# Adding gated expert rows to the residual in memory, in a hybrid S5, RG-LRU and mixture-of-experts block

**Profile.** The page is one execution under the profiler, slowest core; times in us unless marked ns, Lnnn a source line. Parts: engine busy times, 40 slices in busy tenths (PEclk is TensorE's granted clock), DMA queues, the critical chain, the costliest instruction groups (busy, mean ns, idle before and its releaser), DMA issues. The chain is left out here.

```text
span 2816.4 us, 33947 instructions
## 1 busy us (share of the span) xinstructions
PE 2451.8 (87%) x11070; PEld 1989.5 (71%) x11071; DVE 1626.4 (58%) x1856; ACT 1191.2 (42%) x1268; POOL 376.8 (13%) x591
## 2 busy tenths in 40 slices
PE   5999999999999789879887995799999899998850
PEld 4877777877778667767666884678887678786640
DVE  5668657767755555546662214643546765656746
ACT  4566455555555422122211110543445655546622
POOL 3032305131500000000000000100000000100024
PEclk9999999999999899989998996899999999999975
DMA  7474464556465788969976664495667876778749
GB/s 126 145 174 121 127 172 133 162 143 165 130 167 155 218 236 266 273 194 271 293 230 216 198 200 186 174 347 217 225 222 275 330 289 238 280 280 329 288 185 367
DMA packets 493995, 615.82 MB, mean 219 GB/s; under 512 B 52048, under 2 KB 323408, under 8 KB 492368
## 3 DMA queue, kind: packets, MB, share of 16 engines
q1 hardware_dynamic: 451456, 456.51, 52.8%
q10 hardware_dynamic: 30048, 114.83, 10.3%
q0 software_dynamic: 12400, 43.32, 4.7%
HBM read 470.26 MB, written 144.32 MB: 218 GB/s over the span
## 5 line engine op out<-in xcount | busy, mean ns | idle before, releaser
L74 PE MATMUL a_ps<-h_hi,ring_hi 128*128 128x512 f32 x1152 | 460.4, 400 | 4.0 <-DVE h_lo L696 3.7
L76 PE MATMUL a_ps<-h_hi,ring_lo 128*128 128x512 f32 x1152 | 454.9, 395 | 0.0
L75 PE MATMUL a_ps<-h_lo,ring_hi 128*128 128x512 f32 x1152 | 454.6, 395 | 0.0
L124 DVE TENSOR_TENSOR ring_lo<-ring_raw,ring_hi 128x1024 fp32r<-128x1024 f32 x208 | 255.5, 1231 | 254.5 <-ACT ring_hi L117 254.5
L2048 DVE TENSOR_TENSOR w_in_lo<-w_in_raw,w_in_hi 128x2048 fp32r<-128x2048 f32 x128 | 287.5, 2289 | 57.0 <-ACT w_in_hi L1978 57.0
L117 ACT CAST ring_hi<-ring_raw 128x1024 fp32r<-128x1024 f32 x208 | 217.2, 1044 | 210.3 <-PE s_ps_b L76 159.2
L74 PEld LDWEIGHTS a_ps<-h_hi,ring_hi 128*128 128x128 f32 x1152 | 220.7, 192 | 53.7 <-DVE h_lo L696 4.1
L1978 ACT CAST w_in_hi<-w_in_raw 128x2048 fp32r<-128x2048 f32 x128 | 237.5, 1906 | 45.9 <-PEq L1600 27.6
L76 PEld LDWEIGHTS a_ps<-h_hi,ring_lo 128*128 128x128 f32 x1152 | 219.9, 191 | 47.8
L75 PEld LDWEIGHTS a_ps<-h_lo,ring_hi 128*128 128x128 f32 x1152 | 220.4, 191 | 45.6
L74 PE MATMUL e_ps_g<-w_in_hi,e_xt_hi 128*128 (+1 forms) x384 | 161.6, 421 | 54.2 <-DVE w_in_lo L2048 42.5
(11 more groups left out here) (383 smaller groups left out, 4644.9 us busy)
## 6 DMA issues: line engine op xcount, KB each, us to landing
ring_raw<-in_w_in_dram SPq DMA_DIRECT2D x144, 512.0 KB, 4.1
w_in_raw<-in_expert_w_gate_dram SPq DMA_DIRECT2D x32, 2048.0 KB, 8.2
w_in_raw<-in_expert_w_up_dram SPq DMA_DIRECT2D x32, 2048.0 KB, 12.8
w_down_raw<-in_expert_w_down_dram ACTq DMA_DIRECT2D x31, 2048.0 KB, 13.2
y_slots<-e_y ACTq DMA_DIRECT2D x47, 512.0 KB, 5.5
ring_raw<-in_w_lru_out_dram SPq DMA_DIRECT2D x32, 512.0 KB, 5.8
ring_raw<-in_w_s_out_dram SPq DMA_DIRECT2D x32, 512.0 KB, 5.8
p_mix<-mix_t SPq DMA_DIRECT2D x32, 512.0 KB, 5.3
```

The lines of the kernel that those rows point to most:

```text
L74: nc.tensor.matmul(out, l_hi, r_hi, start=start, stop=False)
L75: nc.tensor.matmul(out, l_hi, r_lo, start=False, stop=False)
L76: return nc.tensor.matmul(out, l_lo, r_hi, start=False, stop=stop)
L124: self.nc.vector.tensor_tensor(self.lo[:, slot, :, :], self.raw[:, slot, :, :], self.hi[:, slot, :, :].bitcast(F32), ALU.subtract).then_in ...
```

**Timings so far.**

| | us |
|---|---|
| median of 3 runs (lowest to highest) | 2821.27 (2818.9 to 2831.93) |
| the profiled execution's own time | 2818.38 |
| its span | 2816.4 |
| busy: TensorE, VectorE, ScalarE, GpSimd | 2451.8, 1626.4, 1191.2, 376.8 |
| `place_tokens` to the first gather | 1714 to 1764 |
| `run_experts` | 1764 to 2718 |
| `combine_and_norm` | 2718 to 2816 |

**Reference program.**

```python
# x: (2048, 1024) float32 after the mixers; 32 experts, 2 per token, D_EXPERT = 512
h = rms_norm(x, norm_ffn)
# gate[n, k] and expert_id[n, k]: top group, then top two experts of it
# assignments sorted by expert; every expert's list padded to whole tiles of 128 slots
def expert_block(tok, wt, e):
    xb = h_pad[tok]
    y = (silu(xb @ w_gate[e]) * (xb @ w_up[e])) @ w_down[e]
    return y * wt[:, None]
out = zeros.at[slot_tok].add(y)          # two rows arrive at each token
x = x + out
return rms_norm(x, norm_final)
```

**Modification.** Each expert's evicted tile is multiplied by a per-row gate during the eviction, and GpSimd sends it to `x2` with an indirect transfer that adds in memory. The gates are stored to a table after routing and each tile's 128 gates are gathered from it. `ids` now holds three numbers for each slot: the token, the row of its gate, and the row of `x2`; an empty slot adds to one of 128 zeroed extra rows. The adding transfers of successive tiles wait for each other. GpSimd's round is the adding transfer of tile t, the gather of tile t + 3, and the wait for the adding transfer; before it was the gather of tile t + 2. `y_slots`, its fill with zeros and the gather at the end are gone. TensorE's last round does only the second transposes and the down product.

```diff
+                        sp.dma_start(d["x2"][SEQ:SEQ + P, :].rearrange("p (a d) -> p a d", d=P),
+                                     none[:, :].unsqueeze(1).to_broadcast([P, D_MODEL // P, P])).then_inc(stored, 16)
...
-                nc.gpsimd.iota(tok_high[:, :, :, :], pattern=[[1, T], [0, 2], [0, MAX_TILES]], base=0, channel_multiplier=0, **loose).then_inc(consts, 1)
+                nc.gpsimd.iota(tok_high[:, :, :, :], pattern=[[2, T], [1, 2], [0, MAX_TILES]], base=0, channel_multiplier=0, **loose).then_inc(consts, 1)
...
                 weights.load_first(sp, d)
+                sp.wait_ge(steps, ALL_STEPS)
+                sp.dma_start(d["gate_tab"].rearrange("(p n) o -> p (n o)", p=P),
+                             keep["gates"][:, :, :].rearrange("p t k -> p (t k)")).then_inc(weights.gates_stored, 16)
...
...
-                step(ts_(keep["ids"][:, 0:MAX_TILES], idf[:, :], 0.0, None, ALU.max))
+                code, lane = ps_i[:, 0, :], ps_i[:, 1, :]
+                of = lambda i: keep["ids"][:, 0:MAX_TILES, i]
+                step(ts_(idf[:, 0, :], code, -0.5, 0.5, ALU.add, ALU.mult))
+                step(ts_(idf[:, 0, :], idf[:, 0, :], magic, None, ALU.add))
+                step(ts_(idf[:, 0, :], idf[:, 0, :], magic, None, ALU.subtract))
+                step(stt_(idf[:, 1, :], idf[:, 0, :], float(P), lane, ALU.mult, ALU.add))
+                step(ts_(of(TOKEN), idf[:, 1, :], -1.0, 0.0, ALU.add, ALU.max))
+                step(ts_(idf[:, 2, :], lane, float(N), None, ALU.mult))
+                step(tt_(idf[:, 2, :], idf[:, 2, :], code, ALU.add))
+                step(ts_(of(GATE_ROW), idf[:, 2, :], -float(N), 0.0, ALU.add, ALU.max))
+                step(ts_(idf[:, 3, :], idf[:, 1, :], 0.0, None, ALU.is_equal))
+                step(stt_(idf[:, 3, :], idf[:, 3, :], row[:, 2:3], idf[:, 1, :], ALU.mult, ALU.add))
+                step(ts_(of(SUM_ROW), idf[:, 3, :], -1.0, None, ALU.add))
...
+                step(ts_(keep["tile_end"][:, E + 1:E + 2], end[0:1, E - 1:E], -2.0, None, ALU.add))
...
 
-                used = tiles(sp)
-                sp.wait_ge(idc_done, 1)
-                with sp.Fori(used, MAX_TILES + 1) as t:
-                    sp.dma_start(d["y_slots"][bass.ds(t * P, P), :].rearrange("p (a d) -> p a d", d=ZEROS),
-                                 zero[:, :].unsqueeze(1).to_broadcast([P, D_MODEL // ZEROS, ZEROS])).then_inc(filled, 16)
                 with sp.Fori(2, N_EXPERTS // 2) as i:
                     for j in range(2):
                         next_loads(2 * i + j, j)
-                spare = sp.value_load(keep["tile_end"][0:1, N_EXPERTS + 1:N_EXPERTS + 2], min_val=1, max_val=MAX_TILES)
-                sp.wait_ge(filled, 16 * spare)
-                sp.sem_inc(order, 1)
 
             @block.gpsimd
             def _(pool):
-                nc.gpsimd.memset(zero[:, :], 0.0).then_inc(idc_done, 1)
+                pool.sem_inc(idc_done, 1)
+                pool.sem_inc(y_free, 1)
+                pool.wait_ge(weights.gates_stored, 16)
 
                 def gather(t):
 
                     if not isinstance(t, int) or t > 0:
                         pool.wait_ge(turned, t + 1)
+                        pool.wait_ge(gate_in, 16 * t)
+                        nc.gpsimd.tensor_copy(gate_of[:, bass.ds(t - 1, 1)], gate_row[:, :]).then_inc(gate_kept, 1)
+                        pool.wait_ge(gate_kept, t)
                     pool.sem_inc(order, 1)
-                    nc.gpsimd.tensor_copy(idc[:, :], ids[:, bass.ds(t, 1)]).then_inc(idc_done, 1)
+                    nc.gpsimd.tensor_copy(idc[:, :], ids[:, bass.ds(t, 1), TOKEN:GATE_ROW + 1].rearrange("p a c -> p (a c)")).then_inc(idc_done, 1)
                     pool.wait_ge(idc_done, t + 2)
                     pool.sem_inc(order, 1)
                     nc.gpsimd.indirect_dma_start(out=xg[:, :], out_offset=None, in_=d["h2"],
-                                                 in_offset=bass.IndirectOffsetOnAxis(ap=idc[:, :], axis=0)).then_inc(x_in, 16)
-
+                                                 in_offset=bass.IndirectOffsetOnAxis(ap=idc[:, TOKEN:TOKEN + 1], axis=0)).then_inc(x_in, 16)
+                    nc.gpsimd.indirect_dma_start(out=gate_row[:, :], out_offset=None, in_=d["gate_tab"],
+                                                 in_offset=bass.IndirectOffsetOnAxis(ap=idc[:, GATE_ROW:GATE_ROW + 1], axis=0)).then_inc(gate_in, 16)
+
+                def add_rows(t):
+
+                    nc.gpsimd.tensor_copy(sum_row[:, :], ids[:, bass.ds(t, 1), SUM_ROW:SUM_ROW + 1].rearrange("p a c -> p (a c)")).then_inc(row_done, 1)
+                    pool.wait_ge(row_done, t + 1)
+                    pool.wait_ge(y_out, t + 2)
+                    pool.sem_inc(order, 1)
+                    nc.gpsimd.indirect_dma_start(out=d["x2"], out_offset=bass.IndirectOffsetOnAxis(ap=sum_row[:, :], axis=0),
+                                                 in_=y[:, :], in_offset=None, compute_op=ALU.add).then_inc(summed, 16)
+
+                def rows_added(t):
+                    pool.wait_ge(summed, 16 * t + 16)
+                    pool.sem_inc(y_free, 1)
 
                 gather(0)
                 gather(1)
-                with pool.Fori(0, tiles(pool)) as t:
-                    gather(t + 2)
+                gather(2)
+                last_two = pool.value_load(keep["tile_end"][0:1, N_EXPERTS + 1:N_EXPERTS + 2], min_val=N_EXPERTS - 2, max_val=MAX_TILES - 3)
+                with pool.Fori(0, last_two) as t:
+                    add_rows(t)
+                    gather(t + 3)
+                    rows_added(t)
+                with pool.Fori(last_two, tiles(pool)) as t:
+                    add_rows(t)
+                    rows_added(t)
 
             @block.tensor
...
-                with pe.Fori(0, tiles(pe)) as t:
+                last_tile = tiles(pe) - 1
+                with pe.Fori(0, last_tile) as t:
 
                     expert, slot = expert_of(t + 1), slot_of(t + 1)
                     gate(t + 1, expert, slot)
...
                     up(t + 1, expert, slot)
                     turn_x(t + 2)
                     down(t, expert_of(t))
+                turn_a(last_tile)
+                pe.sem_inc(g_made, 1)
+                pe.sem_inc(u_made, 1)
+                down(last_tile, expert_of(last_tile))
...
                 def take_y(t):
                     act.wait_ge(y_made, t + 1)
-
-                    act.wait_ge(y_sent, 16 * t + 16)
-                    nc.scalar.copy(y[:, :], ps_y[:, :]).then_inc(y_out, 1)
-
-                def store_y(t):
-                    act.wait_ge(y_out, t + 2)
-                    act.dma_start(d["y_slots"][bass.ds(t * P, P), :], y[:, :]).then_inc(y_sent, 16)
+                    act.wait_ge(gate_kept, t + 1)
+                    act.wait_ge(y_free, t + 1)
+                    nc.scalar.activation(y[:, :], ps_y[:, :], ACT.Copy, scale=gate_of[:, bass.ds(t, 1)]).then_inc(y_out, 1)
...
                     split_in(e, j, GATE)
                     if not isinstance(t, int):
                         take_y(t - 1)
-                        store_y(t - 1)
                     split_in(e, j, UP)
...
                 last = tiles(act)
                 take_y(last - 1)
-                store_y(last - 1)
-                act.wait_ge(y_sent, 16 * last + 16)
-                act.sem_inc(order, 1)
...
-                def gather(t):
-                    if t >= DEEP:
-                        pool.wait_ge(combined, made(t - DEEP))
-                    for k in range(2):
-                        nc.gpsimd.indirect_dma_start(out=yg[:, t % DEEP, k, :], out_offset=None, in_=d["y_slots"],
-                                                     in_offset=bass.IndirectOffsetOnAxis(ap=keep["slot"][:, t, k:k + 1], axis=0)).then_inc(y_in[t % DEEP], 16)
-
-                def scale(t):
+                for t in tiles:
...
-                for t in tiles[:DEEP]:
-                    gather(t)
-                for t in tiles:
-                    scale(t)
-                    if t + DEEP < TOK_TILES:
-                        gather(t + DEEP)
...
                 def square(t):
-                    act.wait_ge(combined, made(t))
-                    nc.scalar.activation(sq[:, t % 2, :], xt[:, t % DEEP, :], ACT.Square, accum_out=sst[:, t % DEEP, 0:1]).then_inc(squared, 1)
+                    act.wait_ge(x_in[t % DEEP], 16 * (t // DEEP + 1) + (16 if t % DEEP == 0 else 0))
+                    if t >= 2:
+                        act.wait_ge(squared, t - 1)
+                    nc.scalar.activation(sq[:, t % 2, :], xt[:, t % DEEP, :], ACT.Square, scale=1.0 / math.sqrt(D_MODEL), accum_out=sst[:, t % DEEP, 0:1]).then_inc(squared, 1)
...
                 square(0)
+                square(1)
                 for t in tiles:
-                    if t + 1 < TOK_TILES:
-                        square(t + 1)
+                    if t + 2 < TOK_TILES:
+                        square(t + 2)
                     store(t)
...
```

(108 more changed lines are left out.)

**Predicted.** The prediction took the expert loop as bound by TensorE (busy 890 of 954 us) and the last stage by transfers. Its terms, 2821 - 48 - 12 + 3 + 115, gave 2879 us; it predicted 2875, range 2775 to 2975.

**Outcome.** Change in run time: +2.5%.

| | before | after |
|---|---|---|
| median, us (lowest to highest) | 2821.77 (2818.9 to 2831.93) | 2891.39 (2890.16 to 2901.56) |
| profiled execution's own span, us | 2816.4 | 2888.4 |
| ratio | | 1.0248, 95% interval 1.0214 to 1.0282 |

The account below looks back on a forecast made before the run.

Parts of the forecast that it names:

- The mechanism: Expert loop: gather issued behind the previous tile's accumulating transfer and eviction, so transposes wait; 22 us a tile against 18.1.
- the loop's cost: Expert loop: about 30 of 47 tiles lose 3.9 us each to the late gather, plus 115 us.
- two indirect issues of about 1 us and three small copies: GpSimd in the expert loop: from the eviction's end at 2054.7 these put the gather at about 2058.
- The queue: Expert loop: half a megabyte of read, add and write ahead of the gather; landing taken as 11 us, against 8.3.
- The even 22 us for each tile: Expert loop: 10 + 11 + 1 = 22 us a tile against 18.1.
- the slower tiles hide most of the loss: Expert loop: tiles outside the about 30 at 18.1 us, running at 20 to 23, hide most of it.
- The last stage: Last stage: 16 MB moved instead of 32 at the same rate, about 50 us instead of 98, minus 48.
- The shorter last round: Loop's last round: no gate, up and transpose for a nonexistent tile, about two thirds of 18.1 us, minus 12.
- The wait for the stored gates: At the start: waiting for the stored gates adds 3 us.
- The other side: Expert loop: transfers compete less, gather lands in the 7 us left, 2768 us; chance of over 0.5% faster 0.24.

**Why the prediction was right.**

The prediction was 2875 us, within 2775 to 2975, and slower with 0.68. Measured were 2891.39 us against 2821.77.

**The mechanism held.** The prediction said that the gather of a tile's rows, which had a whole tile to land, would be issued behind the adding transfer and so behind the previous eviction, that TensorE would wait for the rows, and that this closes a loop through the down product and the next eviction. With only the gather moved ahead of the adding transfer the kernel took 2796.02 us instead of 2891.39, and TensorE's wait for rows fell from 123.4 to 8.7 us. That order is the main cause: it costs 95 us, more than the whole loss of 70.

**The size of the loop's cost was near, 115 us for 99, by errors that offset each other.** The loop as a whole is 103 us longer; the 99 are what the first 45 intervals from one eviction to the next grew by together, and the rest is the loop's end, judged below. The prediction put the gather's issue 3.3 us after the eviction and its landing 11 us later. The issue began 3.9 us after the eviction in tiles without weight splits beside it and 7.2 us in tiles with them, and the landing took 6.8 us. The step that failed is "two indirect issues of about 1 us and three small copies". The adding transfer's issue took 1.6 us. Only two of the copies stand behind the eviction. They take 0.2 us alone (0.8 for the one that follows the adding transfer's issue), but 2.0 to 2.3 us beside VectorE's weight splits, and end when a split ends. With these two copies made before the wait for the eviction the kernel took 2820.68 us, 71 us less. So what costs the most is that the copies stand between the eviction and the gather; waiting for the eviction alone, put into the kernel before, cost 21 us. That the splits lengthen the copies is read from the timelines; no run took the splits away. The Trainium skill, SBUF — State Buffer, section "Who interferes with whom", says that "A DVE instruction with two SBUF inputs contends with a GpSimd instruction that reads SBUF". The trace agrees: the split reads the raw and the high weights from SBUF, and a one-word copy beside it took 2.27 us.

**The queue was blamed too much.** The prediction took 11 us for a gather with half a megabyte of read, add and write ahead of it. With a plain write in place of the add the kernel still took 2882.6 us. Issued just after the eviction, the gather landed in 6.8 us behind the adding transfer, in 5.9 behind a plain write, and in 6.2 with no transfer of GpSimd ahead of it (the kernel before, with only its gather held back). At its old, earlier point of the tile it landed in 8.3 us in the kernel before and in 8.4 in the changed kernel with the gather moved ahead. By these medians, what stood ahead of it in the queue was worth less than 1 us.

**The clock was left out.** After a stall of about 4 us TensorE was granted 1.2 GHz for 3.4 us. With the same 3956 matmuls in the loop it was busy 908.9 us in the changed kernel and 876.5 us with the gather moved ahead. Thus 32 us of the 104 that the order adds to the loop are slower matmuls (a granted clock of 0.93 instead of 0.97), and the idle time grew from 75.9 to 147.9 us, or 72.

**The even 22 us for each tile was wrong in shape.** From eviction to eviction it took 18.0 to 18.8 us where GpSimd's copies were short, and 19.3 to 27.7 us after long ones. All of the loss is in the second kind: these 30 intervals, each with a weight split beside the copy of the indices, together grew by 106 us, and the 15 others, without one, shrank by 7. The prediction counted about 30 tiles of 18.1 us that lose 3.9 us each. In the kernel before, 30 of 46 intervals were of 16.8 to 19.8 us; without the last one they grew by 83 us, or 2.9 each. That the slower tiles hide most of the loss held: 16 intervals of 20.2 to 23.8 us together grew by 15.5 us.

**The last stage gave 37 us, not 48.** The term was mis-sized because the rate was held. It moves half the data, at 283 GB/s instead of 348. The waits view of the last stage of the kernel after shows what it waits for:

```profile
ACT f_sq L2165 <- DMA f_xt<-x: 47.7, 14, 17.0
DVE f_o L2188 <- DMA out_dram<-f_o: 28.5, 13, 3.2
```

VectorE waits in 13 of 16 tiles for an output buffer whose store has not landed, ScalarE in 14 for loaded rows. With three input and two output buffers the stage looks bound by round trips more than by rate; no run tested that.

**The shorter last round gave 4 us, not 12, and the loop's end took 8 more.** The last round no longer computes gate and up of a tile that does not exist. From the last eviction but one to the last it is 14.8 us instead of 18.7. The dropped matmuls had covered the split of the last down weights, and now the last down product waits for it, which it did not before:

```profile
PE e_ps_y L74 <- DVE w_down_lo L2080: 6.6, 1, 6.6
```

Then from the last eviction to the last stage it is 11.2 us instead of 3.2, since the last adding transfer has to land; with a plain write it is 7.3. The prediction had no term for it, so the end of the loop costs 4 us where the prediction had a gain of 12. The wait for the stored gates, put at 3 us, took 2.7, and the placement itself began 3.0 us later, for which the prediction had no term and no run shows the cause.

**That the total came within 16 us of the forecast is in part luck.** The gains of the last stage and the last round were 11 and 8 us smaller than put down, and 8 us at the loop's end and 3 before the placement had no term. The loop's cost, 16 us smaller than put down, made up for half of that.

**The other side** was that the gather lands in the time left, at 2768 us. It did not; and even with the gather moved ahead, where TensorE waited for rows only once (8.7 us), the kernel took 2796, since the last stage and the loop's end gave less.

**What to carry to other kernels.**

When an engine issues both a store and the next load, the load inherits every wait of the store: put the load first where its data do not depend on the store. Here that swap turned a loss of 2.5% into a gain of 0.8% over the kernel before. Small copies that prepare a transfer belong ahead of the wait, not behind it, above all on GpSimd while VectorE combines two SBUF operands: here two copies of one and two words took up to 2.3 us each. Work that looks useless can still cover something: the dropped round had hidden a weight split. For a transfer taken off the critical path, count also the one that must land at the end, and do not hold a stage's rate when its data halve.

**What the runs showed of the hardware.**

An indirect transfer of 128 rows of 4 KB took GpSimd 1.63 us to issue as an adding write to `x2`, and 0.99 us as a plain write or a gather. As a write it landed in 6.3 us with the add and in 3.3 us as a plain write, from the issue's start, in the same loop. A gather's issue that took 0.97 to 0.99 us alone took 2.21 us beside VectorE's splits in one kernel and 2.98 us in another. A pause of TensorE of about 4 us was followed by 3.4 us at half the clock.
